# Layer 1's second third of the modulation is computed while layer 0's expert results are combined

## The edit

For layer 1, units 8 to 15 move in STREAM ahead of the layer's projection weights. TensorE multiplies them behind the last expert block of layer 0, into another PSUM bank (2) and in one accumulation over eight units, where it had been two of four. VectorE adds the bias once, behind the five combined tiles, in two spare pieces of SBUF. The loads no longer wait for the fourth tile's gather. Units 16 to 23 are multiplied in the second and third attention tiles, and none in the first and the fourth. In layer 0 nothing moves.

```diff
-    STREAM += [("w", _l, n) for n in range(8)] + [("ada", _l, n) for n in range(8, 24)] + [("w", _l, n) for n in range(8, 12)]
+    STREAM += [("ada", _l, n) for n in range(8, 16) if _l]
+    STREAM += [("w", _l, n) for n in range(8)] + [("ada", _l, n) for n in range(16 if _l else 8, 24)] + [("w", _l, n) for n in range(8, 12)]
...
+        bspare, spare = pool[:, 11264:11776], pool[:, 12288:12800]
...
-        ADA_AT = (0, 0, 1, 1, 1, 1, 0, 0) * NLT + (0,) * NH
-        HALF_AT = {8 * t + 7: t for t in range(NLT)}
+        ADA_AT = [(0, 0, 1, 1, 1, 1, 0, 0) * NLT + (0,) * NH] + [(0,) * NH + (0, 0, 1, 1, 1, 1, 0, 0) * 2 + (0,) * (2 * NH)] * (DEPTH - 1)
+        HALF_AT = [{8 * t + 7: t for t in range(NLT)}] + [{15: 2, 23: 3}] * (DEPTH - 1)
...
         def ada_bank(l, q):
+            if q == 1 and l:
+                return 2
             return 7 if q else 6 if l else 5
...
# SyncE
-                    if i == START[l] + (20 if l == 0 else 12):
+                    if i == START[l] + 20:
...
                     if l > 0 and i < START[l] + RAWS:
                         sp.wait_ge(sem("moe_split_done"), at("moe_split_done", l - 1, 1))
-                        sp.wait_ge(sem(f"y_in{NT - 2}"), 32 * l)
...
# GpSimd, behind the gathers
+                if l + 1 < DEPTH:
+                    bias_in(l + 1, 1)
                 rstd1(l + 1)
+                if l + 1 < DEPTH:
+                    piece_out(l + 1, 1)
...
# ScalarE, before the second chunk of h
+                    if l and k == 1:
+                        act.wait_ge(sem("piece_done"), at("piece_done", l, 2))
...
# VectorE, behind the combined tiles
+                if l + 1 < DEPTH:
+                    dve.wait_ge(sem("ada_read"), at("ada_read", l + 1, 2 * KD))
+                    dve.wait_ge(sem("bias_in"), at("bias_in", l + 1, 2 * 64))
+                    dve.wait_ge(sem("ss1"), at("ss1", l + 1, NT))
+                    dve.tensor_tensor(spare, ps[:, ada_bank(l + 1, 1), :], bspare, ALU.add).then_inc(sem("piece_done"), 1)
...
# TensorE, before the first projection matmul of layer 1
+                            if l and kt == 0:
+                                pe.wait_ge(sem("piece_done"), at("piece_done", l, 2))
...
# TensorE, behind the last expert block
+                if l + 1 < DEPTH:
+                    for n in range(KD, 2 * KD):
+                        ada_mm(l + 1, n)
```

More of the change, by code:

```diff
@@ L480, in bias_in @@
             def bias_in(l, q):
-                if q == 1:
+                if q == 1 and l == 0:
                     pl.wait_ge(sem("sgT_psum"), at("sgT_psum", l, 1))
@@ L487, in bias_in @@
                     c = q * U + j * N
-                    pl.dma_start(bpiece[q][32 * j:32 * j + 32, :], I["b_ada"][l, c:c + N].partition_broadcast(32)).then_inc(sem("bias_in"), 16)
+                    pl.dma_start((bspare if q == 1 and l else bpiece[q])[32 * j:32 * j + 32, :], I["b_ada"][l, c:c + N].partition_broadcast(32)).then_inc(sem("bias_in"), 16)
             def piece_out(l, q):
@@ L494, in piece_out @@
                     c = q * U + j * N
-                    pl.dma_start(modrow[l][:, c:c + N], piece[q][32 * j:32 * j + 2, :]).then_inc(sem("piece_out"), 16)
+                    pl.dma_start(modrow[l][:, c:c + N], (spare if q == 1 and l else piece[q])[32 * j:32 * j + 2, :]).then_inc(sem("piece_out"), 16)
             def rstd1(l):
@@ L513, in _ @@
                     rstd(stat[:, 16 + c:16 + c + n], stat[:, 32 + c:32 + c + n], n, HD, sem("ssqk"), at("ssqk", l, i + 1), sem("rqk"))
-                bias_in(l, 1)
+                if l == 0:
+                    bias_in(l, 1)
                 tap = lambda w: cw[:, w, :].unsqueeze(1).to_broadcast([P, NT, 256])
@@ L541, in _ @@
                 attn_stats(0)
-                piece_out(l, 1)
+                if l == 0:
+                    piece_out(l, 1)
                 bias_in(l, 2)
@@ L730, in _ @@
                         j = t if t < CTX else CTXK
+                        if l and t == 0:
+                            act.wait_ge(sem("piece_out"), at("piece_out", l, 64))
                         act.wait_ge(sem("ssqk"), at("ssqk", l, t + 1))
@@ L990, in half_add @@
                 dve.wait_ge(sem("ada_read"), at("ada_read", l, KD * q + 4 * half + 4))
+                halves = q if l == 0 else 1
                 if half == 0:
@@ L994, in half_add @@
                 else:
-                    dve.wait_ge(sem("piece_half"), at("piece_half", l, q))
+                    dve.wait_ge(sem("piece_half"), at("piece_half", l, halves))
                     dve.tensor_tensor(piece[q], ps[:, ada_bank(l, q), :], piece[q], ALU.add).then_inc(sem("piece_done"), 1)
@@ L1174, in _ @@
                             q_lo(t + 2)
-                    if u in HALF_AT:
-                        half_add(l, HALF_AT[u])
+                    if u in HALF_AT[l]:
+                        half_add(l, HALF_AT[l][u])
                 normalise_attn(NT - 1)
@@ L1434, in ada_mm @@
                 q, kt = divmod(n, KD)
-                group = 4 if q else KD
+                group = 4 if q == 2 or q and l == 0 else KD
                 unit_loaded(pe, "ada", l, n)
@@ L1579, in _ @@
                             if h == 0 and t:
-                                if t % 2:
+                                if l:
+                                    if t == 2:
+                                        pe.wait_ge(sem("piece_half"), at("piece_half", l, 1))
+                                    elif t == 3:
+                                        pe.wait_ge(sem("piece_done"), at("piece_done", l, 3))
+                                elif t % 2:
                                     pe.wait_ge(sem("piece_half"), at("piece_half", l, (t + 1) // 2))
@@ L1588, in _ @@
                     if u < NT * NH:
-                        for j in range(sum(ADA_AT[:u]), sum(ADA_AT[:u + 1])):
-                            ada_mm(l, KD + j)
+                        for j in range(sum(ADA_AT[l][:u]), sum(ADA_AT[l][:u + 1])):
+                            ada_mm(l, (2 * KD if l else KD) + j)
                 pe.wait_ge(sem("attn_done"), at("attn_done", l, 4 * NT))
```

## The computation

```python
for l in range(DEPTH):                        # DEPTH = 2
    mod = silu(c) @ w_ada[l] + b_ada[l]       # w_ada[l]: 1024 x 6144; rows for c and c_ctx
    shift1, scale1, gate1, shift2, scale2, gate2 = split(mod, 6)
    h = rms_norm(x, norm1) * (1 + scale1) + shift1
    q, k, v, su, sv, cb, cc, cx = split(h @ w_in)
    merged = concat(rms_norm(attention(q, k, v)), rms_norm(chunk_sgu(su, sv)), rms_norm(conv(cb, cc, cx)))
    x = x + gate1 * (merged @ w_out)
    h2 = rms_norm(x, norm2) * (1 + scale2) + shift2
    x = x + gate2 * moe(h2)                   # 16 experts, two for each token
```

## Baseline

| what | value |
|---|---|
| time, median of 3 | 1125.9 us |
| profiled execution, its own time | 1123.17 us |
| its span in the profile | 1121.3 us |
| TensorE busy | 937.7 us (84%) |
| VectorE busy | 674.9 us (60%) |
| ScalarE busy | 591.5 us (53%) |
| GpSimd busy | 260.7 us (23%) |
| HBM over the span | 224 GB/s |
| chain that ended last | PE 68%, DMA 10%, DVE 10%, ACT 7% |
| matmuls with w_ada (line 1439) | 62.8 us, idle before them 25.7 us, mostly for its loads |

### Its profile

How to read it: one execution, slowest core, us unless ns; L and a number is a source line. 1 busy time by engine, 2 the same in 40 slices (tenths; PEclk the granted TensorE clock), 3 DMA queues, 4 the chain that set the end, 5 groups by cost and what they waited for, 6 DMA issues and landing times.

```text
span 1121.3 us, 15024 instructions
## 1 busy us (share of the span) xinstructions
PE 937.7 (84%) x5232; PEld 733.4 (65%) x5232; DVE 674.9 (60%) x945; ACT 591.5 (53%) x913; POOL 260.7 (23%) x306
## 2 busy tenths in 40 slices
PE   3799998996999599999329999899789939999920
PEld 0488874765778278888218888467668838888710
DVE  0249315565264699999273941455725669998936
ACT  1662225565232288888275322556623418888732
POOL 3015006212041122220240410620203212222143
PEclk9999998999997699999759999999989959999975
DMA  9956216643153999999771240566313449999853
GB/s 318 285 184 245 75 59 222 242 152 115 56 216 113 381 332 406 418 413 369 185 283 43 77 149 10 202 236 226 113 58 132 158 155 347 400 421 405 342 196 122
DMA packets 85951, 248.36 MB, mean 221 GB/s; under 512 B 25644, under 2 KB 30252, under 8 KB 75656
## 3 DMA queue, kind: packets, MB, share of 16 engines
q1 hardware_dynamic: 72760, 209.54, 50.2%
q0 software_dynamic: 11696, 32.86, 8.5%
q10 hardware_dynamic: 1440, 5.24, 1.2%
HBM read 221.07 MB, written 30.21 MB: 224 GB/s over the span
## 4 chain that ended last, share of the span: by engine, by line
PE 68%; DMA 10%; DVE 10%; ACT 7%; issue 4%; POOL 1%; SPq 0%; ACTq 0%; POOLq 0%; DVEq 0%
PE ps L1421 12%; PE ps L1423 12%; PE ps L1422 12%; DMA pool<-in_moe_w 5%; PE ps L1439 4%; PE ps L1428 4%; PE ps L1430 4%; PE ps L1429 4%; PE ps L1557 3%; PE ps L1572 3%; PE ps L1546 2%; PE ps L1692 2%; ACT wH L856 2%; DVE wL L1227 2%; PE ps L1547 2%
## 5 line engine op out<-in xcount | busy, mean ns | idle before, releaser
L1421 PE MATMUL ps<-wH,actH 128*128 128x512 f32 x608 | 247.0, 406 | 6.8 <-DVE actL L1356 5.4
L1423 PE MATMUL ps<-wH,actL 128*128 128x512 f32 x608 | 240.7, 396 | 0.0
L1422 PE MATMUL ps<-wL,actH 128*128 128x512 f32 x608 | 239.7, 394 | 0.0
L1227 DVE TENSOR_TENSOR wL<-raw,wH 128x2048 fp32r<-128x2048 f32 x64 | 146.0, 2283 | 11.6 <-ACT wH L856 11.4
L856 ACT ACTIVATE wH<-raw 128x2048 fp32r<-128x2048 f32 x64 | 122.4, 1912 | 28.7 <-DMA raw<-in_moe_w 25.5
L1421 PEld LDWEIGHTS ps<-wH,actH 128*128 128x128 f32 x608 | 116.4, 191 | 31.9 <-issue 7.5
L1423 PEld LDWEIGHTS ps<-wH,actL 128*128 128x128 f32 x608 | 115.8, 190 | 25.9
L1422 PEld LDWEIGHTS ps<-wL,actH 128*128 128x128 f32 x608 | 116.4, 191 | 22.6
L1428 PE MATMUL ps<-wH,actH 128*128 128x512 f32 x256 | 105.2, 411 | 4.2 <-DVE wL L1227 2.8
L1430 PE MATMUL ps<-wH,actL 128*128 128x512 f32 x256 | 102.0, 398 | 0.0
L1429 PE MATMUL ps<-wL,actH 128*128 128x512 f32 x256 | 101.0, 395 | 0.0
(11 more groups left out here) (233 smaller groups left out, 1594.8 us busy)
## 6 DMA issues: line engine op xcount, KB each, us to landing
raw<-in_w_ada SPq DMA_DIRECT2D x48, 1024.0 KB, 5.1
raw<-in_moe_w SPq DMA_DIRECT2D x96, 512.0 KB, 8.1
raw<-in_w_in SPq DMA_DIRECT2D x16, 1024.0 KB, 8.4
raw<-in_moe_w SPq DMA_DIRECT2D x16, 1024.0 KB, 12.3
pool<-in_moe_w SPq DMA_DIRECT2D x32, 512.0 KB, 7.8
pool<-in_moe_w SPq DMA_DIRECT2D x16, 1024.0 KB, 11.7
ys<-pool SPq DMA_DIRECT2D x32, 512.0 KB, 10.7
raw<-in_w_out SPq DMA_DIRECT2D x8, 1024.0 KB, 5.2
```

The lines of the kernel that those rows point to most:

```text
L1227: dve.tensor_tensor(wL[:, w, :], mraw[parity][i], f32(wH[:, w, :]), ALU.subtract).then_inc(sem(f"m_lo{i}"), 1)
L1421: pe.matmul(out, aH, wH[:, slot_, cols_], start=first, stop=False)
L1422: pe.matmul(out, aH, wL[:, slot_, cols_], start=False, stop=False)
L1423: return pe.matmul(out, aL, wH[:, slot_, cols_], start=False, stop=last)
```

## Expected

The prediction took TensorE to bound attention, and the expert-row gather, then VectorE's combining, to bound layer 0's end. Its terms, -5 + 7.5 = about +2.5 us, gave 1128.5 us, with a range of 1121 to 1136 us.

## Measured

Change in run time: +1.3%.

The change makes the kernel slower: 1141.86 us (median of four runs, 1137.71 to 1144.93 us) against 1126.6 us (now also the median of four), a ratio of 1.0134 with a 95% interval of 1.0108 to 1.0161, or about 15 us. A later comparison gave 1.0106 (1.0082 to 1.0130). The profiled execution took 1137.71 us, its span is 1135.9 us.

The account below looks back on a forecast made before the run.

Parts of the forecast that it names:

- 7.5 us lost behind layer 0's experts: End of layer 0: moved weight loads beside the expert-row gathers end VectorE's combining 5 to 8 us later; 7.5 us entered.
- 5 us gained in attention: Layer 1's attention: eight units leave at 0.68 us each, 5.4 us at most, taken as 5 us.
- gathers and loads that share evenly: End of layer 0: 5.2 MB of gathers and 8.4 MB of weights share evenly; last tile's rows land near 578 to 580.
- a side case of 1134 us: End of layer 0: the loads take the larger share of transfers from the gathers, giving 1134 us; no separate chance given.
- VectorE's 3.7 alone: End of layer 0: after the last tile's rows land, VectorE still needs 3.7 us for that tile.
- The multiplies were rightly called free: End of layer 0: TensorE is idle there, so the eight moved multiplies themselves cost nothing.
- 0.7 us for each of the four units in the context tile: Layer 1's attention, short context tile: each of four units leaving saves about 0.7 us of the path.

## Looking back

### Why the prediction was wrong

The forecast was slower by 2.5 us, 1128.5 us in a range of 1121 to 1136: 7.5 us lost behind layer 0's experts, 5 us gained in attention. Measured were 1141.86 us. The direction and the place were right: 8 MB of weights meet the gathers of the expert rows. Both terms of the sum failed, the first in its size, the second because a new wait took the gain back.

**The main cause is transfers.** The eight moved units add 8.4 MB to a stretch whose end waits for transfers, and from the first gather to the first projection matmul of layer 1 the changed kernel takes 49.2 us instead of 34.7, 14.5 us more. With the same order, multiplies and waits, but only an eighth of those bytes (the rest of those weights is left out of the result), that stretch was within 0.8 us of its old length, and the kernel took the time of the one before (ratio 1.0001).

**The term that was mis-sized: 7.5 us for gathers and loads that share evenly.** The prediction added 5.2 MB of gathers and 8.4 MB of weights, let them share the bandwidth half and half until about 580 us, had the last tile's rows land at 578 to 580 us, and set 5 to 8 us for that. The last tile's rows landed at 586.8 us, and 14.5 us stand in place of 7.5. Two things were wrong in it.

First, the share. While both moved, the gathers got a third: 34% of the engines' time against 67%, 140 of some 415 GB/s. The prediction did name a larger share for the loads, but as a side case of 1134 us. With the same bytes in contiguous pieces of 2 KB instead of 8 KB the gathers took slightly more than half (55% against 47%), and tiles landed 4.0 us apart instead of 7.5. The Trainium skill (DMA: Bandwidth & Descriptors, section on queues, rings and completion order) says that each engine takes turns between queues packet by packet. That fits in direction with both splits; equal turns by contiguous piece would have given the gathers two thirds with 2 KB, and the trace shows 55%.

Second, the bytes. The sum left out the projection's own weights, though the kernel before moves 4.2 MB of them in the 30 us from 550 us, beside 5.2 MB of gathers. In the changed kernel they follow the moved units in the same queue. When the moved units were in, by about 577.5 us, 2.0 MB of the gathers' queue were still to come; at 400 GB/s they would have landed by about 582.5 (an estimate), but the projection's weights took 1.4 MB beside them, and the last rows came at 586.8. So about 4 of the 7 to 9 us by which those rows came late are the projection's weights (from the same estimate), and the share alone explains only the rest. Behind the landing ScalarE's scaling and VectorE's combining took 5.1 us to the last square, where the prediction counted VectorE's 3.7 alone.

**A fair share would not have saved it.** Before the change the engines moved 315 GB/s in the 30 us from 552 us and 415 after, so 3.0 MB had room there, of 8.4. The other 5.4 MB take 13 us at 415 GB/s, an estimate that comes near the 14.5 measured. Who waits for them depends on the order, that somebody waits does not: with the 2 KB pieces the first projection matmul still came 9.5 us later than before, since the projection's first weights stood behind the moved loads; with the loads held until the fourth tile's rows had landed, 12.0 us later. The multiplies were rightly called free (0.8 us with an eighth of the bytes). The prediction looked at TensorE's idle time and at the gathers, and missed that the next weights stand in the same queue.

**The gain in attention was real, and a new wait ate it.** The 5 us for eight units less were close: with the bias of the last third loaded early, projection and attention took 231.2 us instead of 235.5, a gain of 4.2 us. Attention alone, from the first query transposes in its first tile, took 105.6 instead of 111.1 us; the projection ahead of it took 1.2 us more. In the change as made projection and attention took 235.4 us. The last third is now multiplied one tile earlier, but its bias was still loaded behind the first tile's statistics, and VectorE stood 3.2 us, with TensorE behind it. The prediction didn't follow that load. With the bytes cut to an eighth and the bias early the kernel was 0.23% faster than before (ratio 0.9977), which is about what the move is worth when both costs are gone.

**The price of a unit isn't uniform, and the 5 us were in part luck.** The prediction took 0.7 us for each of the four units in the context tile too, 2.7 us in all. From the first query transposes in the context tile to the first in the next one TensorE took 12.9 us before and 12.4 to 12.5 in all seven runs without those units, so they were worth 0.4 to 0.5 us together. There the chain of waits stands while VectorE subtracts (728.58 to 731.25 us). The fourth and fifth tiles, which lost the other four units, took 55.7 us before and 50.7 to 52.5 in the same seven runs, 3.2 to 5.0 us less in place of 2.7. What gave the time beyond the units wasn't tested.

### What to carry to other kernels

An idle TensorE is room for multiplies, not for their operands: before moving work into a gap, add up the bytes that the transfer queues already carry there until the next consumer, its own weights included, and compare them with what the engines moved when full. Two queues need not share evenly: here loads in contiguous pieces of 8 KB pushed a gather of 4 KB rows to a third. And when work is moved earlier, follow each of its small inputs too: a 256 KB bias that stayed in its old place took back nearly all that was gained.

### What the hardware showed beyond that

In the context tile VectorE's subtraction of two SBUF operands, 0.69 us elsewhere, took 2.17 us before and 2.67 us after, with GpSimd's convolution running on SBUF at the same time. The rows are from the timeline of the kernel after:

```profile
727.81 2.89 POOL L527 TENSOR_TENSOR pool<-pool,misc 128x1280 f32<-128x1280 f32 x1
728.58 2.67 DVE L1070 TENSOR_TENSOR actL<-pool,actL 128x512 fp32r<-128x512 f32 x1 [0.84 <-ACT actL L704]
730.78 3.22 POOL L528 TENSOR_TENSOR pool<-pool,misc 128x1280 f32<-128x1280 f32 x1
```

The subtraction ends 0.47 us after GpSimd's next instruction has begun. That is so in all eight profiles (0.46 or 0.47 us), though the subtraction lasts from 1.60 us (with the bias early) to 2.67 us: the later in GpSimd's running instruction it starts, the shorter it is. So it waits for that instruction to end. The Trainium skill (SBUF — State Buffer, section on who interferes with whom) says that a VectorE instruction with two SBUF inputs contends with a GpSimd instruction that reads SBUF, and that the ports they share are locked by one of them. The eight profiles agree.

With the units gone, TensorE had less to do there. The granted clock was 0.50 (1.2 GHz) from 728 to 734 us, where it was 0.85 from 713 to 719 us, the like stretch of the kernel before. The small matmuls took 0.41 to 0.47 us instead of 0.28 to 0.33, which may be another reason why leaving work out of this tile gained little; no run separated the two.
